# An attention stage with the output product in sixteen units over all four groups, and every engine's order rewritten

## The chip, the core and the metric

The kernel runs on one core of one Trainium2 chip. The metric is device time in microseconds of one execution, the median of three runs. The core has a matrix engine (TensorE, PE in the rows, with its weight loads as PEld), VectorE (DVE), ScalarE (ACT), GpSimd (POOL) and SyncE (SP), which mostly issues DMA. Each engine runs its own instruction stream in order, and they meet through semaphores.

## The reference, cut to what matters

One layer of a diffusion trunk: modulated projections, windowed grouped-query attention with a sink logit, a residual LayerNorm, a routed mixture of 16 experts and a second LayerNorm. The change lies in attention and the first LayerNorm alone:

```python
def attend_block(start):
    ...
    s_loc = jnp.where(valid, s_loc, NEG_INF)
    s_ctx = jnp.einsum("bqhgd,bchd->bhgqc", qb, kc).astype(jnp.float32)
    sinks = jnp.broadcast_to(sink_logit, s_ctx.shape[:-1] + (1,))
    p = jax.nn.softmax(jnp.concatenate([s_ctx, s_loc, sinks], axis=-1), axis=-1).astype(v.dtype)
    return (jnp.einsum("bhgqc,bchd->bqhgd", p[..., :n_ctx], vc)
            + jnp.einsum("bhgqk,bkhd->bqhgd", p[..., n_ctx:n_ctx + span], vb))
...
x = layer_norm(DEEPNORM_ALPHA * x + g1 * y, ln1_g[i], ln1_b[i])      # y = heads @ w_o
f = expert_choice_ffn(x * (1 + sc2) + sh2, moe_router[i], ...)       # router logits of every token
```

There are 2048 tokens, 16 heads of 64 in 4 groups that share keys and values, a window of 128 tokens to each side (384 keys), 256 context keys and one sink.

## The kernel before, in words

`attention` (line 545) works on 16 tiles `i` of 128 tokens, and in each on 4 groups `g` of 4 heads. All engines walk the same (i, g) steps; a step is called a group below. Work on one (tile, group) is spread over successive steps:

- In its own step the four scores S0 to S3 (`scores`, line 965): two 384-column products with the window's keys, two 128-column mask products (lines 975 and 976), two 256-column products with the context keys and a 1-column product for the sink (line 980), into one of two PSUM slots `ps_s`. DVE takes the maximum (line 872) and ACT the exponential (line 780); a slot is free once its exponential is done.
- One step later POOL multiplies the probabilities by the inverse of their sum (line 740).
- Two steps later five times T, P, L: T (line 990) transposes four 128x128 blocks into one of two PSUM banks `ps_pt`; ACT copies the high part `pt_hi` (line 788), DVE takes the remainder `pt_lo` (line 886); P and L (lines 1003, 1006) multiply both with the values into `ps_o`. T may overwrite a bank once `pt_lo` of two T before is done.
- Three steps later ACT copies the lower half of `ps_o` to `o_low` (line 808) and DVE adds it into `o_sum` (line 895). Only then may the next P0 start on `ps_o`.

The output product with w_o is split into 16 units (two halves of 8) of three 512-column products each (line 1018) into the bank `ps_y`. Before, all of them stand in steps g = 3 (half 0) and g = 0 (half 1), eight each; `o_hi` (line 822) and `o_lo` (POOL, line 746) are made once for each tile from all 1024 columns. The bank `ps_y` also takes the transposed tokens (line 1032, called X here) in g = 1, and the router logits (line 1040, R) and their transpose (line 1046, Y) in g = 2.

The orders are written by hand: `ORDER` for PE and DVE, `ORDER_ACT` for ACT, the same for every g. For tile 0 ACT also fetches w_o in four pieces into the one buffer `wo_raw` (each DMA waits until the piece before is split) and makes `wo_hi` (line 773) at the end of each group; DVE makes `wo_lo` (line 864) at the end of its group, and after the fourth runs `prepare_rows`, eight operations. POOL's part for a tile is LayerNorm: `rstd`, `z` (line 734), `t_out` (lines 752, 754) and `r_out` (lines 757, 759).

Of the kernel before, what the change touches and what calls it, by code (L numbers as in the profile page):

```python
# [544 lines left out]
def attention(nc, d, io, scratch, const, k_ctx, v_ctx, aff):  # L545
# [3 lines left out]

    SLOT = 2 * BANK  # L550
# [5 lines left out]
    LG = BANK // 2  # L556
    HP = d.H // 2

    with ExitStack() as ctx:
# [27 lines left out]
        mask = sb("mask", [P, 3, P], BF16)  # L587
# [11 lines left out]
        rstd = sb("rstd", [P, 1])  # L599
        lg_t = sb("lg_t", [d.E, P])  # L600
# [9 lines left out]
        rows_loaded, rows_mid, rows_ready = sem("rows_loaded"), sem("rows_mid"), sem("rows_ready")  # L610
# [20 lines left out]
        def run(eng, body, ahead=0):  # L631

            for i in range(3):
                body(i)
            with eng.Fori(3, NT - 1) as i:
# [15 lines left out]
        ORDER_ACT = (("T", 0), ("S", 0), ("T", 1), ("T", 2), ("S", 1), ("T", 3), ("S", 2), ("T", 4), ("S", 3))  # L651

        UNITS = {place: k for k, place in enumerate((("T", 2), ("P", 1), ("S", 2), ("L", 1),
                                                     ("L", 2), ("P", 3), ("L", 3), ("L", 4)))}

        def shift(i, g, steps):

            return i + (g + steps) // G, (g + steps) % G

        @block.sync
        def _(sp):
# [1184 lines left out]
```

## Time and profile before

| | us |
|---|---|
| median of 3 runs | 3643.97 (3643.18 to 3644.67) |
| the profiled execution's own time | 3644.52 |
| its span | 3642.8 |
| PE busy | 3433.2 (94%) |
| DVE busy | 2050.1 (56%) |
| ACT busy | 1499.9 (41%) |
| POOL busy | 867.1 (24%) |

The span has three large parts: the projections up to about 434 us, attention from 447.8 us (its first matmul) to about 1335 us, and after a short routing stage the experts from about 1400 us to the end. A PE matmul's record begins when it starts and lasts until its modelled end, so that records overlap; the distance from one start to the next is what an instruction costs in a dense stream. The number in square brackets is time in which the engine had nothing running, and behind the arrow what it waited for.

### The profile page before, as it was taken

How to read it: one execution, taken by the hardware profiler on the slowest of the kernel's cores; microseconds unless marked ns; L12 is line 12 of the kernel's file. 1: busy time of each engine (PE TensorE's matmuls, PEld its weight loads, DVE VectorE, ACT ScalarE, POOL GpSimd, SP SyncE). 2: the span in 40 equal slices, each digit the busy share in tenths (PEclk: the TensorE clock that was granted, in tenths of full speed). 3: DMA queues.
4: the chain of work that ended last, by engine and by line, in shares of the span. 5: the costliest groups of instructions: out<-in, count | busy, mean ns of one | idle time of the engine just before them, and what ended most of it. 6: DMA issues, size and time to landing. Idle time of an engine off the chain costs nothing.

```text
span 3642.8 us, 48743 instructions
## 1 busy us (share of the span) xinstructions
PE 3433.2 (94%) x17312; PEld 2755.1 (76%) x17312; DVE 2050.1 (56%) x2364; ACT 1499.9 (41%) x1836; POOL 867.1 (24%) x652
## 2 busy tenths in 40 slices
PE   4999779999999957999999999999999999999997
PEld 1888657777777736888888888888888888888885
DVE  2556466666666645555555555555555555555666
ACT  1222255555555512443343443443343433433442
POOL 2343124555555630000000000000000000000556
PEclk8999889999999978999999999999999999999999
DMA  7354532333333334566566566566566566566774
GB/s 244 121 177 150 189 106 84 100 94 96 98 100 93 96 118 139 185 207 208 182 208 199 176 209 202 184 207 207 185 207 197 180 209 198 184 207 203 248 271 144
DMA packets 340680, 620.61 MB, mean 170 GB/s; under 512 B 18276, under 2 KB 104324, under 8 KB 338564
## 3 DMA queue, kind: packets, MB, share of 16 engines
q1 hardware_dynamic: 313640, 569.69, 46.0%
q0 software_dynamic: 10080, 36.97, 4.4%
q10 hardware_dynamic: 16896, 13.11, 1.2%
q8 instruction: 39, 0.64, 0.1%
q14 instruction: 25, 0.20, 0.0%
HBM read 545.64 MB, written 74.09 MB: 170 GB/s over the span
## 4 chain that ended last, share of the span: by engine, by line
PE 57%; DVE 2%; POOL 1%; ACT 1%; issue 1%; DMA 0%; POOLq 0%; DVEq 0%; ACTq 0%
PE ps_a L1750 27%; PE ps_b L1750 27%; PE ps_et L1691 2%; DVE w_lo L1118 1%; POOL rstd L1447 0%; ACT w_hi L1115 0%; PE ps_i L1681 0%; DVE stats L1578 0%; DMA xg<-tok_scr,index 0%; POOL tile L1453 0%; DMA spare<-res_scr,index_near 0%; POOL tile L1451 0%; POOL spare L1451 0%; POOL spare L1453 0%; DVE y L1601 0%
## 5 line engine op out<-in xcount | busy, mean ns | idle before, releaser
L1118 DVE TENSOR_TENSOR w_lo<-raw,w_hi 128x2048 fp32r<-128x2048 f32 x384 | 896.7, 2335 | 971.1 <-ACT w_hi L1115 971.1
L1115 ACT ACTIVATE w_hi<-raw 128x2048 fp32r<-128x2048 f32 x384 | 735.6, 1916 | 1275.3 <-PE ps_a L1750 676.6
L1519 POOL DMA_INDIRECT res_scr<-y,index_out x30 | 67.0, 2233 | 1604.3 <-DVE y L1572 1484.8
L1750 PE MATMUL ps_b<-w_hi,xt_hi 128*128 128x512 f32 x1024 | 402.7, 393 | 0.0
L1750 PE MATMUL ps_a<-w_hi,xt_hi 128*128 128x512 f32 x1024 | 400.2, 391 | 0.0
L1750 PE MATMUL ps_b<-w_hi,xt_lo 128*128 128x512 f32 x1024 | 399.4, 390 | 0.0
L1750 PE MATMUL ps_b<-w_lo,xt_hi 128*128 128x512 f32 x1024 | 399.2, 390 | 0.0
L1750 PE MATMUL ps_a<-w_hi,xt_lo 128*128 128x512 f32 x1024 | 398.9, 390 | 0.0
L1750 PE MATMUL ps_a<-w_lo,xt_hi 128*128 128x512 f32 x1024 | 398.4, 389 | 0.0
L886 DVE TENSOR_TENSOR pt_lo<-ps_pt,pt_hi 128x512 fp32r<-128x512 f32 x320 | 219.2, 689 | 154.1 <-ACT pt_hi L788 152.1
L740 POOL TENSOR_SCALAR prob<-prob,inv 128x641 f32<-128x641 f32 x256 | 201.2, 808 | 345.4 <-DVE inv L879 345.4
L788 ACT ACTIVATE pt_hi<-ps_pt 128x512 fp32r<-128x512 f32 x320 | 191.0, 598 | 208.1 <-PE ps_pt L990 204.3
L872 DVE TENSOR_REDUCE neg_max<-ps_s 128x1 f32<-128x641 f32 x256 | 209.7, 819 | 118.2 <-PE ps_s L980 117.9
L780 ACT ACTIVATE prob<-ps_s,neg_max 128x641 f32<-128x641 f32 x256 | 203.2, 794 | 139.9 <-DVE neg_max L872 139.8
L1750 PEld LDWEIGHTS ps_a<-w_hi,xt_lo 128*128 128x128 f32 x1024 | 192.2, 188 | 40.4
L1750 PEld LDWEIGHTS ps_b<-w_hi,xt_lo 128*128 128x128 f32 x1024 | 192.2, 188 | 40.3
L1750 PEld LDWEIGHTS ps_a<-w_lo,xt_hi 128*128 128x128 f32 x1024 | 192.3, 188 | 39.8
L1750 PEld LDWEIGHTS ps_a<-w_hi,xt_hi 128*128 128x128 f32 x1024 | 192.2, 188 | 39.7 <-DVE xt_lo L1392 0.2
L1750 PEld LDWEIGHTS ps_b<-w_lo,xt_hi 128*128 128x128 f32 x1024 | 192.4, 188 | 39.1
L1750 PEld LDWEIGHTS ps_b<-w_hi,xt_hi 128*128 128x128 f32 x1024 | 192.4, 188 | 38.8
L1750 PE MATMUL ps_a<-w_hi,ht_hi 128*128 128x512 f32 x512 | 205.4, 401 | 0.0
L1750 PE MATMUL ps_b<-w_hi,ht_hi 128*128 128x512 f32 x512 | 203.8, 398 | 1.2 <-DVE w_lo L1118 1.2
(237 smaller groups left out, 6396.1 us busy)
## 6 DMA issues: line engine op xcount, KB each, us to landing
raw<-in_moe_w SPq DMA_DIRECT2D x192, 2048.0 KB, 7.9
k_in<-kt_scr SPq DMA_DIRECT2D x64, 384.0 KB, 4.2
ada_raw<-in_ada_w SPq DMA_DIRECT2D x16, 1024.0 KB
qt_scr<-qt_out SPq DMA_DIRECT2D x16, 1024.0 KB, 4.6
q_in<-qt_scr SPq DMA_DIRECT2D x64, 256.0 KB, 3.6
v_in<-v_scr SPq DMA_DIRECT2D x64, 192.0 KB, 3.7
ada_raw<-in_ada_w SPq DMA_DIRECT2D x4, 2048.0 KB, 17.4
x_in<-in_x SPq DMA_DIRECT2D x16, 512.0 KB, 5.7
```

The costliest lines, as they stand in the source:

```text
L740: last = pool.tensor_scalar(prob[pg][:, h, :], prob[pg][:, h, :], inv[pg][:, h:h + 1], 1.0, ALU.mult, ALU.mult)
L780: act.activation(prob[g][:, h, :], ps_s[h % 2][:, W0:C1 + 1], ACT.Exp, bias=neg_max[g % 2][:, h:h + 1], accum_out=total[g][:, h:h + 1]).th ...
L788: act.activation(pt_hi[b][:], ps_t[b][:], ACT.Copy).then_inc(pt_hi_done, 1)
L872: dve.tensor_reduce(neg_max[g % 2][:, h:h + 1], ps_s[h % 2][:, W0:C1 + 1], AX_X, ALU.max, negate=True).then_inc(maxed, 1)
L886: dve.tensor_tensor(pt_lo[b][:], ps_t[b][:], pt_hi[b][:].bitcast(F32), ALU.subtract).then_inc(pt_lo_done, 1)
L1115: eng.activation(self.w_hi[b][:], src, ACT.Copy).then_inc(self.w_hi_done, 1)
L1118: eng.tensor_tensor(self.w_lo[b][:], src, self.w_hi[b][:].bitcast(F32), ALU.subtract).then_inc(self.w_lo_done, 1)
L1519: pool.indirect_dma_start(scratch["res"], bass.IndirectOffsetOnAxis(ap=index_out[s][:], axis=0), y[:, s, :], None, compute_op=ALU.add).the ...
L1691: last = pe.transpose(bank[:, k, s * P:(s + 1) * P], source(s, k), const["ident"][:])
L1750: last = pe.matmul(acc[:, s, :], x[:, k0 + k, rows], w[b][:, k, :], start=(first and k == 0 and i == 0), stop=(stop and k == KH - 1 and i ...
```

## The change

The output product's sixteen units are spread: three in g = 0, three in g = 1, five each in g = 2 and g = 3 (half 0 in g = 1 and 2, half 1 in g = 3 and 0). So `o_hi` and `o_lo` are made chunk by chunk, 256 columns for each group, and the LayerNorm of a tile moves by a step. Tokens (X), logits (R) and their transpose (Y) no longer use `ps_y`, but the two banks of the transposed probabilities, in a ring with the T's (`RING`, `bank_free`). PE, ACT, DVE and POOL each have one list for every g. In the lists A is `o_low`, J the join into `o_sum`, C the split of a chunk, H and V `pt_hi` and `pt_lo`, E the exponential, M the maximum, I the inverse, N on POOL the normalising, G and D the gating and adding of `ps_y`, N on DVE the variance, and Z, T, R on POOL the three parts of LayerNorm.

A score's two mask products become one of 256 columns, and the sink's 1-column product stands ahead of it. In tile 0 `wo_lo` moves from DVE to POOL, ahead of POOL's normalising; `prepare_rows` shrinks to three DVE operations spread over three groups and four ACT copies; the first w_o piece is fetched only when the first queries and keys are in. For the last tile the LayerNorm goes to ACT and DVE instead of POOL.

```diff
-        ORDER = (("S", 0), ("T", 0), ("S", 1), ("T", 1), ("P", 0), ("L", 0), ("T", 2), ("P", 1), ("S", 2), ("L", 1),
-                 ("T", 3), ("P", 2), ("L", 2), ("T", 4), ("P", 3), ("S", 3), ("L", 3), ("P", 4), ("L", 4))
-
-
-        ORDER_ACT = (("T", 0), ("S", 0), ("T", 1), ("T", 2), ("S", 1), ("T", 3), ("S", 2), ("T", 4), ("S", 3))
-
-
-        UNITS = {place: k for k, place in enumerate((("T", 2), ("P", 1), ("S", 2), ("L", 1),
-                                                     ("L", 2), ("P", 3), ("L", 3), ("L", 4)))}
...
+        ORDER = (words("S0 T0 T1 S1 O5 P0 T2 L0 S2 P1 L1 O6 T3 O7 P2 T4 L2 S3 P3 X0 L3 X1 P4 L4"),
...
+                 words("T0 S0 S1 T1 P0 O3 T2 O4 L0 S2 P1 L1 T3 S3 P2 L2 T4 P3 O5 O6 P4 O7 L3 L4"),
...
+        ORDER_DVE = (words("M0 J0 I0 V0 V1 V2 M1 M2 G0 V3 V4 M3 D0 N0"),
...
+        ORDER_POOL = (words("C0 N0 Z0"),
+                      words("N0 T0 C0"),
...
+        RING = [(g, w) for g in range(G) for w in ORDER[g] if w[0] in "TXRY"]
+        BANK_OF = {place: k % 2 for k, place in enumerate(RING)}
+        assert len(RING) == KB * G + 4
...
+            def split_wo(n):
+                cols = slice(n * WOC, (n + 1) * WOC)
+                pool.wait_ge(wo_hi_done, n + 1)
+                pool.tensor_tensor(wo_lo[:, :, cols], wo_raw[:], wo_hi[:, :, cols].bitcast(F32),
+                                   ALU.subtract).then_inc(wo_lo_done, 1)
+
+            def normalise(i, g):
+                pool.wait_ge(inverted, 4 * i + g + 1)
+                apart(pool, const["carried"])
+                for h in range(HG):
+                    last = pool.tensor_scalar(prob[g][:, h, :], prob[g][:, h, :],
+                                              inv[g][:, h:h + 1], 1.0, ALU.mult, ALU.mult)
+                last.then_inc(normed, 1)
...
             def body(i):
                 for g in range(G):
...
+                    if isinstance(i, int) and i == 0:
+                        split_wo(g)
+                    ni, ng = shift(i, g, -1)
+                    ci, cg = shift(i, g, -3)
+                    for what, n in ORDER_POOL[g]:
+                        if what == "N" and tile(ni):
+                            normalise(ni, ng)
...
                 for part in range(2):
                     pe.matmul(s[:, W0:W1], q[:, h, :], k[:, part, :], start=(part == 0), stop=False)
-                left = 2 if isinstance(i, int) and i == 0 else 0
-                right = 2 if isinstance(i, int) and i == NT - 1 else 1
-                pe.matmul(s[:, W0:W0 + P], const["ident_bf"][:], mask[:, left, :], start=False, stop=False)
-                pe.matmul(s[:, W1 - P:W1], const["ident_bf"][:], mask[:, right, :], start=False, stop=True)
+                column = HG * g + h
+                pe.matmul(s[:, C1:C1 + 1], ones[:], sink_key[:, column:column + 1], start=True, stop=True)
+                variant = {0: 1, NT - 1: 2}.get(i, 0) if isinstance(i, int) else 0
+                pe.matmul(s[:, W0:W1].rearrange("p (b n) -> p b n", n=P)[:, 0:3:2, :], const["ident_bf"][:],
+                          mask[:, variant], start=False, stop=True)
                 for part in range(2):
-                    pe.matmul(s[:, W1:C1], q[:, h, :], k_ctx[:, g, part, :], start=(part == 0), stop=(part == 1))
-                column = HG * g + h
-                last = pe.matmul(s[:, C1:C1 + 1], ones[:], sink_key[:, column:column + 1], start=True, stop=True)
+                    last = pe.matmul(s[:, W1:C1], q[:, h, :], k_ctx[:, g, part, :], start=(part == 0), stop=(part == 1))
                 last.then_inc(scored, 1)
 
-            def turn(i, g, j):
...
+            def bank_free(i, place):
+
+                k = RING.index(place)
+                for _ in range(len(RING)):
+                    i, k = (i, k - 2) if k >= 2 else (i - 1, k - 2 + len(RING))
+                    g, (what, n) = RING[k]
+                    pi, pg = shift(i, g, -2)
+                    if what == "T" and tile(pi):
+                        pe.wait_ge(pt_lo_done, KB * (4 * pi + pg) + n + 1)
+                        return
+                    if what != "T" and tile(i - 3):
+                        done, count = {"X": (tt_moved, 2 * (i - 3) + n + 1), "R": (lg_moved, i - 2),
+                                       "Y": (lg_expd, i - 2)}[what]
+                        pe.wait_ge(done, count)
```

On PE, in tile 2, one group that has no unit of the output product before (the loop body's groups g = 1 and 2 read the same): `ps_pt` is T, `ps_o` is P and L, `ps_s` a score.

```order
743 L990 MATMUL ps_pt<-ident,prob 128x128 x4
744 L1003 MATMUL ps_o<-pt_hi,v_in 128x512
745 L1006 MATMUL ps_o<-pt_lo,v_in 128x512
746 L990 MATMUL ps_pt<-ident,prob 128x128 x4
747 L1003 MATMUL ps_o<-pt_hi,v_in 128x512
748 L972 MATMUL ps_s<-k_in,q_in 128x384 x2
749 L975 MATMUL ps_s<-mask,ident_bf 128x128
750 L976 MATMUL ps_s<-mask,ident_bf 128x128
751 L978 MATMUL ps_s<-k_ctx,q_in 128x256 x2
752 L980 MATMUL ps_s<-sink_key,ones 128x1
```

After, in the same tile, from the two T at the start of g = 0 on; `ps_y` is a unit of the output product.

```order
651 L1129 MATMUL ps_pt<-ident,prob 128x128 x8
652 L1100 MATMUL ps_s<-k_in,q_in 128x384 x2
653 L1102 MATMUL ps_s<-sink_key,ones 128x1
654 L1104 MATMUL ps_s<-mask,ident_bf 128x2x128
655 L1107 MATMUL ps_s<-k_ctx,q_in 128x256 x2
656 L1157 MATMUL ps_y<-wo_hi,o_hi 128x512
657 L1157 MATMUL ps_y<-wo_lo,o_hi 128x512
658 L1157 MATMUL ps_y<-wo_hi,o_lo 128x512
659 L1142 MATMUL ps_o<-pt_hi,v_in 128x512
660 L1129 MATMUL ps_pt<-ident,prob 128x128 x4
```

Between the T's and the first P there now stand a score and a unit, and the score ends in 256-column products instead of the 1-column one.

On POOL, at the start of attention, before (`prob` is the normalising, four instructions for each group):

```order
66 L720 AFFINE_SELECT mask<-mask 128x128
67 L722 AFFINE_SELECT mask<-mask 128x128
68 L740 TENSOR_SCALAR prob<-prob,inv 128x641 x24
69 L746 TENSOR_TENSOR o_lo<-o_sum,o_hi 128x1024
70 L740 TENSOR_SCALAR prob<-prob,inv 128x641 x12
```

and after:

```order
68 L763 AFFINE_SELECT mask<-mask 128x128 x2
69 L769 TENSOR_TENSOR wo_lo<-wo_raw,wo_hi 128x8x256 x2
70 L776 TENSOR_SCALAR prob<-prob,inv 128x641 x4
71 L769 TENSOR_TENSOR wo_lo<-wo_raw,wo_hi 128x8x256
72 L776 TENSOR_SCALAR prob<-prob,inv 128x641 x4
73 L769 TENSOR_TENSOR wo_lo<-wo_raw,wo_hi 128x8x256
74 L776 TENSOR_SCALAR prob<-prob,inv 128x641 x4
75 L788 TENSOR_TENSOR o_lo<-o_sum,o_hi 128x256 x2
```

The normalising of each of the first three groups now stands behind a `wo_lo` that waits for `wo_hi` of the same step.

## Rows read from the trace of the kernel before

**Rows 1.** Busy time in two stretches: start:end, length, then each engine, clock, DMA.

```profile
495.00:520.00 25.00, 13.46 (x73) 9.94 (x72) 17.83 (x24) 9.25 (x17) 3.14 (x4) 0.73 0.16 40
...
700.00:800.00 100.00, 96.43 (x594) 74.22 (x593) 66.33 (x117) 57.81 (x124) 54.70 (x46) 1.00 0.33 100
```

**Rows 2.** PE's waits from 560 to 1200 us: total us, times, longest.

```profile
PE ps_o L1003 <- DVE o_sum L895: 10.1, 35, 0.4
```

**Rows 3.** Timeline of PE: start, us, instruction; the router logits of two tiles.

```profile
681.80 1.92 PE L1040 MATMUL ps_y<-tt,router 128*16 128x128 f32 x16
...
1247.64 1.92 PE L1040 MATMUL ps_y<-tt,router 128*16 128x128 f32 x16
```

**Rows 4.** Timeline of PE in a dense group of the loop.

```profile
660.61 0.52 PE L972 MATMUL ps_s<-k_in,q_in 128*128 128x384 f32 x2
...
661.42 0.48 PE L1018 MATMUL ps_y<-wo_hi,o_hi 128*128 128x512 f32 x1
661.74 0.39 PE L1018 MATMUL ps_y<-wo_lo,o_hi 128*128 128x512 f32 x1
661.97 0.40 PE L1018 MATMUL ps_y<-wo_hi,o_lo 128*128 128x512 f32 x1
...
664.03 0.60 PE L990 MATMUL ps_pt<-ident,prob 128*128 128x128 f32 x4
664.38 0.47 PE L1018 MATMUL ps_y<-wo_hi,o_hi 128*128 128x512 f32 x1
```

**Rows 5.** Timeline of ACT, DVE and PE around T, P and L.

```profile
664.67 0.60 ACT L788 ACTIVATE pt_hi<-ps_pt 128x512 fp32r<-128x512 f32 x1 [0.22 <-PE ps_pt L990]
...
665.30 0.69 DVE L886 TENSOR_TENSOR pt_lo<-ps_pt,pt_hi 128x512 fp32r<-128x512 f32 x1 [0.90 <-ACT pt_hi L788]
...
693.68 0.49 PE L1003 MATMUL ps_o<-pt_hi,v_in 128*128 128x512 f32 x1 [0.39 <-DVE o_sum L895]
694.22 0.50 PE L1006 MATMUL ps_o<-pt_lo,v_in 128*128 128x512 f32 x1
```

**Rows 6.** Chain that ended last: start, us; 1-column products in the experts stage.

```profile
1422.05 0.79 PE ps_i L1681 x32
```

**Rows 7.** Timelines of PE, ACT and DVE at the start of attention.

```profile
447.80 0.98 PE L972 MATMUL ps_s<-k_in,q_in 128*128 128x384 f32 x2 [13.63 <-DMA k_in<-kt_scr]
...
467.64 1.90 ACT L773 ACTIVATE wo_hi<-wo_raw 128x2048 fp32r<-128x2048 f32 x1
...
467.87 1.09 PE L990 MATMUL ps_pt<-ident,prob 128*128 128x128 f32 x4
...
469.57 2.29 DVE L864 TENSOR_TENSOR wo_lo<-wo_raw,wo_hi 128x2048 fp32r<-128x2048 f32 x1 [2.76 <-ACT wo_hi L773]
...
510.21 0.76 PE L1003 MATMUL ps_o<-pt_hi,v_in 128*128 128x512 f32 x1 [11.28 <-DVE o_sum L895]
```

**Rows 8.** Timeline of POOL in the loop.

```profile
677.07 3.78 POOL L734 TENSOR_SCALAR z<-z,mean_var,rstd 128x1024 f32<-128x1024 f32 x1 [0.22 <-POOL rstd L731]
681.61 3.14 POOL L740 TENSOR_SCALAR prob<-prob,inv 128x641 f32<-128x641 f32 x4 [0.76 <-DVE inv L879]
686.05 2.39 POOL L746 TENSOR_TENSOR o_lo<-o_sum,o_hi 128x1024 fp32r<-128x1024 f32 x1 [1.30 <-ACT o_hi L822]
688.41 2.38 POOL L752 TENSOR_TENSOR t_out<-z,row_tg 128x1024 f32<-128x1024 f32 x1
```

**Rows 9.** Timelines of PE and DVE at the end of attention.

```profile
1272.71 0.47 PE L1003 MATMUL ps_o<-pt_hi,v_in 128*128 128x512 f32 x1 [0.74 <-DVE o_sum L895]
...
1296.78 0.51 PE L1018 MATMUL ps_y<-wo_hi,o_hi 128*128 128x512 f32 x1 [3.08 <-POOL o_lo L746]
...
1307.13 0.50 PE L1018 MATMUL ps_y<-wo_hi,o_hi 128*128 128x512 f32 x1 [2.95 <-DVE z L912]
...
1314.57 0.69 DVE L912 TENSOR_TENSOR z<-ps_y,row_g 128x512 f32<-128x512 f32 x1 [6.04 <-PE ps_y L1018]
...
1326.85 1.12 PE L1032 MATMUL ps_y<-ident,t_out 128*128 128x128 f32 x4 [4.64 <-POOL t_out L754]
```

More of the change, by code:

```diff
@@ L629, in attention, with run @@
         block = ctx.enter_context(nc.Block())
-        def run(eng, body, ahead=0):
-            for i in range(3):
+        def run(eng, body):
+            for i in range(4):
                 body(i)
-            with eng.Fori(3, NT - 1) as i:
+            with eng.Fori(4, NT - 1) as i:
                 body(i)
@@ L735, in body @@
-                    pi, pg = shift(i, g, -1)
-                    if tile(pi):
-                        pool.wait_ge(inverted, 4 * pi + pg + 1)
-                        apart(pool, const["carried"])
-                        for h in range(HG):
-                            last = pool.tensor_scalar(prob[pg][:, h, :], prob[pg][:, h, :],
-                                                      inv[pg][:, h:h + 1], 1.0, ALU.mult, ALU.mult)
-                        last.then_inc(normed, 1)
-                    if g == 2 and tile(i - 1):
-                        pool.wait_ge(o_hi_done, i)
-                        wait(pool, y_summed, 2 * (i - 1))
-                        pool.tensor_tensor(o_lo[:], o_sum[:], o_hi[:].bitcast(F32), ALU.subtract).then_inc(o_lo_done, 1)
@@ L823, in body @@
-                    if g == 2 and tile(t):
-                        act.wait_ge(lg_maxed, t + 1)
-                        act.activation(lg_exp[:], ps_y[:, LG:LG + d.E], ACT.Exp, bias=lg_max[:],
-                                       accum_out=lg_sum[:]).then_inc(lg_expd, 1)
+                    ci, cg = shift(i, g, -3)
+                    for what, n in ORDER_ACT[g]:
+                        if what == "A" and tile(ci):
+                            lower(ci, cg)
+                        if what == "C" and tile(ci):
+                            split_o(ci, cg)
+                        if what == "E" and tile(i):
+                            exp(i, g, n)
+                        if what == "H" and tile(pi):
+                            part(pi, pg, (g, ("T", n)), n)
+                        if what == "X" and tile(t):
+                            move_tt(t, n)
+                        if what == "M" and tile(t):
+                            move_logits(t, (g, ("R", 0)))
+                        if what == "Z" and tile(t):
+                            exp_logits(t, (g, ("Y", 0)))
@@ new lines, in body @@
+                        if what == "N" and tile(i - 2):
+                            variance(i - 2)
+                        if what == "Z" and tile(i - 3):
+                            max_logits(i - 3, (g, ("Y", 0)))
+                        if what == "F" and tile(i - 3):
+                            affinities(i - 3)
+                    if isinstance(i, int) and i == 0 and g > 0:
+                        prepare_rows(g - 1)
+                    if isinstance(i, int) and i == LAST + 2 and g == 0:
+                        last_tile()
@@ L986, in turn @@
+            def turn(i, g, place, j):
                 if j == 0:
                     pe.wait_ge(normed, 4 * i + g + 1)
[L988 removed]
                 for h in range(HG):
[L990 removed]
+                    last = pe.transpose(ps_t[BANK_OF[place]][:, h, :], prob[g][:, h, j * P:(j + 1) * P], const["ident"][:])
                 last.then_inc(turned, 1)
```

361 lines of the change are left out of this document (213 added, 148 removed).

## The prediction

> **What bounds the kernel now.** I first read the busy times by stretch. In the middle of attention PE is busy 96% of the time at full clock, DVE 66%, ACT 58%, POOL 55% [rows 1]. So PE sets the pace and the others have room. Next, the distance between the same instruction in two tiles: the router logits stand at 681.80 and 1247.64 us, eleven tiles apart, so a tile takes 51.44 us [rows 3]. The largest wait of PE sums to 10.1 us in 640 us [rows 2], 0.8 us a tile, which looks like little to win. But a matmul's record runs to its modelled end, so short stands are covered by it, and the distances of starts are the better measure.
>
> In a dense group [rows 4] a 512-column matmul costs 0.23 us (661.74 to 661.97; 661.42 to 661.74 is 0.32, as it follows a score). Four transposes cost 0.36 (664.03 to 664.38), a score 0.81 (660.61 to 661.42), and what follows a score or transposes costs 0.09 or 0.08 more, as its weights were not covered. The work of a tile: 48 output matmuls and 40 probability matmuls at 0.23, 20.2 us; 20 T at 0.44, 8.8; 16 scores at 0.90, 14.4; two X at 0.44, 0.9; logits and their transpose 2.1 (1.92 [rows 3] and a fifth). Sum 46.4. So 5.0 us of each tile are stands. Where: after T's start `pt_hi` starts at 0.64 and `pt_lo` at 1.27, which ends at 1.96 [rows 4, 5]. The groups without output units have just scores, 0.8 us each, to put between, and P0 also waits for `o_sum`: 693.68 after 0.39 of waiting, and then 0.54 to L0 in place of 0.23 [rows 5]. In the groups with eight units nothing stands, since they fill it.
>
> **The change, part by part.**
>
> Spreading the units. Every group now has 2.1 to 3.5 us of work that depends on nothing recent. I laid the durations of the rows onto the new lists, group by group (`pt_hi` 0.60, `pt_lo` 0.69 [rows 5], maximum and exponential 0.8 to 0.9). g = 0 sums to 10.6 us of PE work, g = 1 to 11.8, g = 2 and 3 to 11.1 each, 44.6 in all with the cheaper score below. T to its own P is over 1.29 us nearly everywhere. Two stands are left: T2 of g = 0 waits 0.25 for `pt_lo` of T0, as DVE has M0, J0 and I0 ahead of it, and L0 of g = 3 waits 0.37 (J0 and M0 ahead of V0). Several others meet with 0.1 us to spare, so I add 0.4: 1.0 of stands for 5.0 before. Bounds: 0 (all hidden) and 3.5 (the in-order lists of DVE, some 10 us of work in the 11 of g = 0 and g = 3, pass each delay on).
>
> The score. It loses one of seven matmuls, with the same 1537 columns. A 512-column matmul costs 0.213 for its columns at 2.4 GHz and 0.017 beyond. With the same surcharge the new score is two of 384 columns (0.355), one 1-column at 0.025 (32 such in 0.79 us [rows 6]), three of 256 (0.37): 0.75, perhaps 0.77 with a load behind the sink, and its successor's weights are covered by a 256-column matmul in place of a 1-column one. So 0.13 less than 0.90, 16 times: 2.1 us a tile. Bounds: 0, and 0.22 a score (3.5 a tile), when only the columns are left.
>
> Here a rule of the Trainium skill speaks against it: "TensorE: Matmul & The Clock Gate", section "Wait — 56ns, not 53.3ns?", has warm matmuls start N/2.4 ns and 2.5 ns apart, so that one matmul fewer of equal columns is worth 2.5 ns a score, 0.6 us in the kernel. By that rule the old score would be 0.66 us; the trace has 0.81 and 0.09 behind it, and the sum goes by the rows.
>
> X, R and Y in the probabilities' banks. No instruction more; X loses its wait for `ps_y`, R needs `pt_lo` of a T some 3 us back. Cost 0, hidden by R's neighbours; without that cover 1 us a tile (one `pt_lo`). `o_lo` and `o_hi` in quarters: POOL pays 0.6 for each chunk (2.39 in all as before [rows 8]), ACT's fixed costs rise by some 0.3 a tile, off the path.
>
> So a full tile takes 46.4 - 2.1 + 1.0 = 45.3, that is 6.1 less. From the first P of (tile 1, g = 0) at 510.21 to that of (tile 16, g = 0) at 1272.71 it is 762.5 us [rows 7, 9]: 13 full tiles (668.7) and the thinner tiles 1 and 2 (93.8). These lack X and R, tile 1 also half of the output product; by the same lists 42 each, 84. Middle: 13 x 6.1 + 9.8 = 89 us gained.
>
> The start. `wo_lo` on POOL costs twice the 2.39 us of `o_lo` [rows 8] for twice the columns, 4.8 (2.29 on DVE), and it stands ahead of the normalising that T0 waits for. `wo_lo` in turn waits for `wo_hi`, made after the last exponential of the step. So from the last exponential of g = 1 (467.64 [rows 7]; I take it unchanged, since the next piece of w_o also waits for POOL) it is 1.9 + 4.8 + 3.1 = 9.8 us to T0 of g = 2, at 477.4 in place of 467.87, and PE's scores stand behind T0. Then T0, S0, S1 and T1 at the lower clock take 4.4, so P0 comes 14 us after that exponential; before it was 1.9 + 2.3 + ACT's 0.6 and gaps, 5.5. Loss 8.5, and the same again for g = 3. In the third (tile 1, g = 0) PE stood 11.28 us before P0 for DVE's `wo_lo` and `prepare_rows` [rows 7]; now about as long for POOL: gain 0.8. Start: 16 us lost. The first score, which waited 13.63 for `k_in` beside the w_o transfer, comes some 2 us sooner, but the chain hangs on POOL: nothing counted. Bounds: 0 and 25 (each new stand also lowers the clock; it was 0.73 in a stretch with 11 us of stand [rows 1]).
>
> The end. From the P at 1272.71 to X of the last tile it was 54.1 us [rows 9], with stands of 3.08, 2.95 and 4.64 and sixteen units after the last P. Now half 0 of the last tile stands in steps with P's. Sum: rest of g = 0, 7; g = 1, 9.3; g = 2, five units and 1.3 of waits, 4.8; a wait for POOL's `r_out` of tile 14 (`z` 3.8, `t_out` 4.8, `o_lo`, `r_out` 4.8 in a row [rows 8]), 3.9; eight units of 0.7, 5.6; at the lower clock for some, 0.8. 31.4. Then gate, add, statistics and rstd as before 3.4, the shift 0.4, ACT 1.1, two half operations of DVE of 0.7 and gaps 1.5: 37.8. Gain 16 (bounds 8 and 22).
>
> **Sum.** -89 + 16 - 16 = -89 us. Against the profiled execution's 3644.5 that is 3555.5; the median is 0.5 lower, so I say 3555.
>
> **Rivals.**
>
> 1. The columns alone count. If the score's surcharge does not hang on the number of matmuls, or the strided output of the 256-column mask product costs it again, 2.1 us a tile come back: 16 x 2.1 = 34, so 3589. For it: the mask's records stand 0.07 and 0.03 apart, less than their columns. Against: the 0.09 behind each score goes in any case.
> 2. The lists lock. DVE fills most of g = 0 and 3, one late M delays E, that the next score, and each group keeps 0.9 us of stand: 3.5 a tile in place of 1.0, 14 x 2.5 = 35, 3590. For it: five meetings with 0.1 us to spare. Against: a delay in one group is caught in g = 1, where R gives DVE 1.9 us.
> 3. The start does not lose. If POOL is quicker than twice 2.39, or w_o is split sooner, the 16 us shrink, and with fewer stands than I add the time is 3535. Against: the POOL list has the normalising behind `wo_lo`, plainly.
> 4. Slower than before: POOL's chain. From D and the variance at the end of g = 0, POOL must do rstd and `z` (4.6), N (3.1), `t_out` (4.8) and the chunk (0.6), 13.1 us, before unit O4 of g = 2, 14.1 us later. If it is late, PE stands in each tile. From 6.4 us late a tile (89/14) the gain is gone; at 7.5 it is 14 x 7.5 = 105, 3660. For it: 1 us of slack, POOL in order. Against: POOL has 29 us of work in 45, and all its rows here are steady.
>
> **How the numbers follow.** Forecast 57%; its own range is 3538 to 3575 (the stands 0.4 to 2 a tile, start 8 to 22). Rival 1 10%, rival 2 14%, rival 3 13%, rival 4 6%. The range from 3530 to 3594 takes in the first three rivals near their values and leaves 2 in 10 for worse mixtures and the fourth. Below 3636 (0.2%, about what can be told from no change, is 7 us) lies all but rival 4 and a piece of 2: faster 0.93, same 0.01, slower 0.06.
>
> **What would show it.** Right: logits of two tiles 45.3 us apart; score to successor 0.75 to 0.78 with no 0.32 behind it; PE standing three times about 10 us behind a POOL normalising in tiles 0 and 1; X of the last tile some 38 us after the first P of tile 16. Wrong: a tile over 47 us with PE waits on `pt_lo` or on an exponential (rival 2), a score still near 0.90 (rival 1), PE waiting on `o_lo` at O4 of g = 2 (rival 4).

## The result and the profile after

The kernel after took 3594.73 us (median of 4 runs, 3592.9 to 3597.35), the kernel before 3644.32 beside it (4 runs, 3643.18 to 3644.68). The ratio is 0.9864 with a 95% interval of 0.985 to 0.9877. So it is faster, but by 50 us instead of the 89 forecast, and 3594.7 lies just outside the range of 3530 to 3594 (two of the four runs lie inside it).

The page of after, its span and busy times:

```profile
span 3595.6 us, 48323 instructions
PE 3364.2 (94%) x17056; PEld 2718.3 (76%) x17056; DVE 2068.0 (58%) x2360; ACT 1518.7 (42%) x1889; POOL 884.3 (25%) x704
```

The two stretches of [rows 1]:

```profile
495.00:520.00 25.00, 11.50 (x61) 8.73 (x60) 10.09 (x16) 11.08 (x18) 8.49 (x6) 0.72 0.29 92
700.00:800.00 100.00, 96.02 (x610) 76.08 (x609) 74.33 (x125) 62.85 (x138) 60.27 (x55) 1.00 0.33 100
```

PE's waits from 560 to 1200 us (total, times, longest), as in [rows 2]:

```profile
PE ps_o L1145 <- DVE pt_lo L991: 22.4, 26, 1.7
PE ps_y L1157 <- POOL o_lo L788: 0.7, 1, 0.7
```

More work stands in 100 us of the middle than before (610 PE rows for 594), and PE's largest wait has grown, from 10.1 us on `o_sum` to 22.4 on `pt_lo`, with single waits of 1.7 us where the longest had been 0.4.

The logits, answering [rows 3]:

```profile
676.67 1.92 PE L1177 MATMUL ps_pt<-tt,router 128*16 128x128 f32 x16
...
1150.37 1.92 PE L1177 MATMUL ps_pt<-tt,router 128*16 128x128 f32 x16
```

They are ten tiles apart: 47.37 us a tile, 4.07 less than 51.44. The forecast had 45.3.

Where the time went, between the marks of [rows 7, 9]. The timelines of PE and DVE after have the first P of (tile 1, g = 0), the first P of (tile 16, g = 0), and the last affinities (F):

```profile
529.94 0.45 PE L1142 MATMUL ps_o<-pt_hi,v_in 128*128 128x512 f32 x1
1231.29 0.47 PE L1142 MATMUL ps_o<-pt_hi,v_in 128*128 128x512 f32 x1
1287.00 0.23 DVE L1013 TENSOR_SCALAR aff<-lg_exp,lg_inv 128x16 f32<-128x16 f32 x1
```

Before, the last F stood at 1335.60. So the start lost 19.7 us (510.21 to 529.94; forecast 16), the middle gained 61.2 (762.5 to 701.35; forecast 89), and the end gained 7.2 (62.9 to 55.7; forecast 16). Sum 48.7; the two profiled executions are 47.2 apart. Against the forecast of 89 some 40 us are missing: 28 in the middle, 9 at the end, 4 at the start.

**What stands in the middle.** The timelines of DVE, POOL and PE of after in one g = 2. F takes 2.33 to 2.49 us in 13 of the 16 tiles, always beside `r_out`, and 0.23 in the last three:

```profile
881.99 0.15 DVE L1011 RECIPROCAL lg_inv<-lg_sum 128x1 f32<-128x1 f32 x1
882.21 2.41 POOL L816 TENSOR_TENSOR r_out<-z,row_rg 128x1024 f32<-128x1024 f32 x1
882.32 2.33 DVE L1013 TENSOR_SCALAR aff<-lg_exp,lg_inv 128x16 f32 x1 [0.17 <-DVE lg_inv L1011]
884.56 1.54 DVE L977 TENSOR_REDUCE neg_max<-ps_s 128x1 f32<-128x641 f32 x2
884.75 0.39 PE L1145 MATMUL ps_o<-pt_lo,v_ctx 128*128 128x512 f32 x1
886.03 0.67 DVE L991 TENSOR_TENSOR pt_lo<-ps_pt,pt_hi 128x512 fp32r<-128x512 f32 x1
886.76 0.51 PE L1145 MATMUL ps_o<-pt_lo,v_ctx 128*128 128x512 f32 x1 [1.62 <-DVE pt_lo L991]
```

F multiplies 16 columns and takes 0.23 us when POOL does nothing beside it (the row at 1287.00). Here it takes 2.33 and ends with POOL's `r_out`: 882.32 + 2.33 = 884.65, 882.21 + 2.41 = 884.62. Two maxima and a `pt_lo` stand behind it in DVE's list. They keep their own durations (1.54 for two, 0.67) beside POOL's next instruction, the second half of `r_out`; they only start late. PE gets from one `pt_lo` product to the next in 2.01 us instead of 0.23.

### The profile page after: what moved, and what is told of

The parts are those of the page before. It is cut to its first block, busy times and chain, and to the rows that moved or that the text cites. A ratio compares the mean times of both kernels' runs of the same rounds, so it can differ in the third digit from the quotient of the medians.

```text
span 3595.6 us, 48323 instructions
## 1 busy us (share of the span) xinstructions
PE 3364.2 (94%) x17056; PEld 2718.3 (76%) x17056; DVE 2068.0 (58%) x2360; ACT 1518.7 (42%) x1889; POOL 884.3 (25%) x704
## 4 chain that ended last, share of the span: by engine, by line
PE 58%; DVE 2%; POOL 1%; ACT 1%; issue 1%; DMA 0%; POOLq 0%; DVEq 0%; ACTq 0%
PE ps_a L1890 28%; PE ps_b L1890 28%; PE ps_et L1831 2%; DVE w_lo L1258 1%; POOL rstd L1587 0%; PE ps_i L1821 0%; ACT w_hi L1255 0%; DVE stats L1718 0%; DMA xg<-tok_scr,index 0%; POOL tile L1593 0%; DMA spare<-res_scr,index_near 0%; POOL tile L1591 0%; POOL spare L1591 0%; POOL spare L1593 0%; DVE y L1741 0%
## 5 line engine op out<-in xcount | busy, mean ns | idle before, releaser
L1129 PE MATMUL ps_pt<-ident,prob 128*128 128x128 f32 x1280 | 189.0, 277 | 33.1 <-POOL prob L776 30.5
```

Source lines behind the costliest of these rows:

```text
L1129: last = pe.transpose(ps_t[BANK_OF[place]][:, h, :], prob[g][:, h, j * P:(j + 1) * P], const["ident"][:])
```

## Experiments

Each is the kernel after with the edit shown, unless said otherwise; times are medians, seven to nine runs of before stood beside them, at 3644.8 to 3645.8 (one, at 3646.5, beside the two runs with added operations, which are not in the table: one run each, 3572.70 and 3572.63). Runs of one kernel lie 2 to 9 us apart (the widest are those of before beside "F later", 3643.80 to 3653.03), so a difference of medians of 2 or 3 us shows nothing. A ratio is to before. A tile is worked out from the logits' rows as above.

| run | us | logits at, tiles | a tile | PE's waits, 630 to 1144.7 |
|---|---|---|---|---|
| after | 3594.73 | 676.67, 1150.37, 10 | 47.37 | 20.1 `pt_lo` |
| F later | 3572.99 | 720.11, 1130.09, 9 | 45.55 | 2.2 |
| F, accumulator form | 3570.51 | 673.36, 1128.09, 10 | 45.47 | 2.2 |
| F beside normalising | 3570.78 | 676.32, 1085.29, 9 | 45.44 | 2.3 |
| old score | 3612.88 | 680.96, 1164.44, 10 | 48.35 | 11.6 |
| sink last | 3607.92 | 680.18, 1159.50, 10 | 47.93 | 14.2 |
| two masks | 3602.16 | 678.15, 1155.86, 10 | 47.77 | 15.5 |
| before, new score | 3629.18 | 676.98, 1132.12, 9 | 50.57 | 23.3 (before: 14.2) |
| POOL: N first | 3576.46 | | as after | |
| `wo_lo` on DVE | 3577.01 | | as after | |
| other start | 3570.43 | | as after | |
| other end | 3594.90 | | as after | |
| all repairs | 3541.57 | 646.84, 1102.63, 10 | 45.58 | 2.2 |

**F moved.** Theory: POOL's instruction holds F, and PE's stand follows. Rival: DVE's list is full (rival 2 of the prediction).

```diff
-words("J0 M0 V0 M1 I0 V1 V2 V3 F0 M2 M3 V4"),
-words("J0 M0 V0 V1 G0 V2 I0 M1 V3 M2 M3 V4 D0")
+words("J0 M0 V0 M1 I0 V1 V2 V3 M2 M3 V4"),
+words("J0 M0 V0 V1 G0 V2 F0 I0 M1 V3 M2 M3 V4 D0")
```

> The changed kernel with one DVE entry moved: F (two operations, the affinities) from g = 2, where it runs beside POOL's r_out and takes 2.33 us instead of 0.23, to g = 3 ahead of the inverse I, where POOL has nothing to do. Theory 1 (F is held up by POOL's instruction, and all of PE's stand of about 1.7 us at L1 of g = 2 follows from it): F 0.23, PE's distance from one Pl to the next there back to some 0.25, a tile 47.37 - 1.7 = 45.7 us, 14 tiles times 1.7 = 24 less, so about 3571. Theory 2 (DVE's list is full around the group's end, F is only where the delay shows): POOL's next work holds something else or M and V are late anyway, a tile stays above 47 and the time is 3590 to 3597. Theory 3 (F's own two operations, wherever they stand, cost 0.4): 3595 as well.

The time is 3572.99 (ratio to before 0.9796, 0.978 to 0.9812), 21.7 below after; the tile 45.55. The groups of DVE's lines from 560 to 1150 us, first of after and then of this run (count, busy, mean ns):

```profile
L1013 DVE TENSOR_SCALAR aff<-lg_exp,lg_inv 128x16 f32 x10 | 23.3, 2335 | 1.7 <-DVE lg_inv L1011 1.7
```

```profile
L1013 DVE TENSOR_SCALAR aff<-lg_exp,lg_inv 128x16 f32 x10 | 2.3, 234 | 1.7 <-DVE lg_inv L1011 1.7
```

DVE has the same entries as in after, one of them elsewhere, so a full list was not the cause.

**F in its place, in another form.** Same engine, same neighbours, only the operation's form differs.

```diff
-                  None, ALU.mult).then_inc(aff_done, 1)
+                  None, ALU.mult, op1=ALU.add, accum_out=aff_sum[:]).then_inc(aff_done, 1)
```

> The changed kernel with F where it was, on the same engine, beside the same r_out, but in the form of the same DVE operation that also writes a sum to a spare column. Theory 1b (any DVE operation that reads SBUF is held by POOL's instruction): F still 2.3, time 3595. Theory 2 (position alone): 3595, with F short but PE standing as before.

3570.51 (0.9792, 0.9776 to 0.9808). The timelines of DVE and POOL of this run:

```profile
871.45 0.23 DVE L1014 TENSOR_SCALAR_CACHE_REDUCE aff<-lg_exp,lg_inv 128x16 f32 x1 [0.19 <-DVE lg_inv L1012]
871.61 0.08 DVE L1014 DVE_READ_ACCUMULATOR aff<-lg_exp,lg_inv 128x1 f32 x1
```

```profile
871.32 2.40 POOL L817 TENSOR_TENSOR r_out<-z,row_rg 128x1024 f32<-128x1024 f32 x1
```

F starts 0.13 us into `r_out` and takes 0.23. So neither POOL's being busy as such nor F's place costs anything; the plain form of the operation does, beside `r_out`.

By the Trainium skill, "SBUF — State Buffer", section "Who interferes with whom", DVE's plain copies and scalar operations can enter a mode that takes the ports shared with GpSimd, for the whole instruction, and the form that also writes an accumulator cannot. The trace agrees: 2.33 against 0.23 us.

**F beside the normalising**, whose operations on POOL have one tensor as input and last 0.8 us.

```diff
+words("J0 M0 V0 V1 G0 V2 I0 M1 F0 V3 M2 M3 V4 D0")   # g = 3; out of g = 2
```

> The changed kernel with F moved to g = 3 behind the inverse and one maximum, so that it meets POOL's normalising (four operations of 0.81) instead of r_out (2.4). DVE stands 1.4 us there. Theory 1 (DVE's plain f32 operation waits for the end of the one POOL instruction that runs): F takes 0.3 to 1.0 instead of 2.33, the stand covers it, a tile 45.6, 3571 to 3575. Theory 1c (it waits until POOL is idle): F up to 2.5, V3 late by 1, a tile 46.3 to 46.8, 3583 to 3590. Rival (only two-input operations of POOL hold it, the normalising has one): F 0.23, 3573.

3570.78, F 0.23. That met my rival and not theory 1, but F started at 883.64, some 0.07 us before the first of the four normalising operations ended, so the run could not tell the two. Two more could, with small DVE operations at three places of each tile of "F moved":

```diff
-words("J0 V0 M0 V1 I0 M1 V2 M2 V3 M3 V4 Z0"), words("J0 M0 V0 M1 I0 V1 V2 V3 M2 M3 V4"),
+words("J0 V0 Q0 M0 V1 I0 M1 V2 M2 Q1 V3 M3 V4 Z0"), words("J0 M0 V0 M1 I0 V1 Q2 V2 V3 M2 M3 V4"),
+    if what == "Q":
+        dve.tensor_scalar(spare_out[n][:], spare_in[:], 1.0, None, ALU.mult)
+        # second run: dve.tensor_tensor(spare_out[n][:], spare_in[:], spare_in2[:], ALU.add)
```

> The kernel of the run with F moved to g = 3, plus three small DVE operations in each tile that compute nothing the output needs: the same form as F (f32, 128x16, SBUF to SBUF, one input), one in g = 1 while POOL makes z (a one-input operation of 3.8 us), one in g = 1 while POOL makes t_out (two inputs, 2.4 us), one in g = 2 during the normalising (one input, four of 0.8). Read are their durations alone. Theory A (only a POOL operation with two SBUF inputs holds up F's form): 0.23, 1.5 to 2.0, 0.23. Theory B (any POOL operation holds it to that operation's end; F beside the normalising met the gap between two by chance): 1.5 to 2.8, 1.5 to 2.0, 0.3 to 0.7. Theory B is what a rule of the Trainium skill says (SBUF - State Buffer, Who interferes with whom).

> The same with the three small DVE operations as additions of two SBUF inputs, 128x16. In the start of attention a two-input DVE operation and the normalising stretched each other (3.74 and 4.12 instead of 1.3 and 3.14). Theory A (two inputs against two inputs only): 0.2, 1.5 to 2.0, 0.2. Theory B (any POOL operation that reads SBUF): all three held, 1.5 to 2.8, 1.5 to 2.0, 0.3 to 0.7.

The timelines of DVE and POOL of the first (the second has 0.17, 0.71 and 0.54 at the same places):

```profile
857.38 0.16 DVE L1086 TENSOR_SCALAR spare_out<-spare_in 128x16 f32<-128x16 f32 x1
862.46 0.72 DVE L1086 TENSOR_SCALAR spare_out<-spare_in 128x16 f32<-128x16 f32 x1
870.44 0.55 DVE L1086 TENSOR_SCALAR spare_out<-spare_in 128x16 f32<-128x16 f32 x1
```

```profile
856.25 3.78 POOL L801 TENSOR_SCALAR z<-z,mean_var,rstd 128x1024 f32<-128x1024 f32 x1 [0.22 <-POOL rstd L796]
862.35 0.81 POOL L778 TENSOR_SCALAR prob<-prob,inv 128x641 f32<-128x641 f32 x1
863.11 2.40 POOL L810 TENSOR_TENSOR t_out<-z,row_tg 128x1024 f32<-128x1024 f32 x1
870.15 0.81 POOL L778 TENSOR_SCALAR prob<-prob,inv 128x641 f32<-128x641 f32 x1 [1.49 <-DVE inv L989]
```

The second operation was meant for `t_out`, but began before it, met the last normalising piece and ended with it (862.46 + 0.72 = 863.18; 862.35 + 0.81 = 863.16), the third likewise with the first piece (870.99; 870.96). In one tile near the end the second did meet `t_out`, 1.25 us after its start, and took 1.14 (1.12 in the second run), to its end. So a one-input POOL operation holds them too, to its own end, and theory A falls.

The first operation looks free beside `z`, one input and 3.78 us long: 0.16 us. But in all eleven tiles where it took 0.16 or 0.17 it started 1.1 to 1.4 us after `z`. In the four other tiles it started earlier, 0.55 to 0.91 us after `z`, and took 0.29 to 0.66. The same two timelines have the earliest:

```profile
584.53 0.66 DVE L1086 TENSOR_SCALAR spare_out<-spare_in 128x16 f32<-128x16 f32 x1
583.98 3.79 POOL L801 TENSOR_SCALAR z<-z,mean_var,rstd 128x1024 f32<-128x1024 f32 x1 [0.22 <-POOL rstd L796]
```

584.53 + 0.66 is 1.21 us after `z` began, and in the other three tiles the operation ended 1.20 or 1.21 us after it as well; the second run has the same four tiles and the same 1.21. So `z` holds DVE too, but only in its first 1.2 us. Theory B as I wrote it is right that `z` holds and wrong on how long. For comparison, an estimate: the normalising takes 0.81 for 641 columns, which would be 1.3 for the 1024 of `z`. Why `z` lets go there and lasts 2.6 us longer (it has two scalars a partition, a subtraction and a product) stays open.

The same section of the Trainium skill has DVE operations with two SBUF inputs held by any GpSimd instruction that reads SBUF, the one-input form by any at all, and the ports held for the whole instruction. Beside the normalising, `t_out` and `r_out` the trace agrees; beside `z` it agrees for 1.21 us of 3.78 and differs behind that, and there the measurement stands.

**The score.** Four runs: the old score in the new kernel, its two halves apart, and the new score in the old kernel.

```diff
 # old score: both edits below
-pe.matmul(s[:, C1:C1 + 1], ones[:], sink_key[...], start=True, stop=True)      # sink last: moved behind
 ...                                                                            # the context products
-pe.matmul(s[:, W0:W1].rearrange(...)[:, 0:3:2, :], const["ident_bf"][:], mask[:, variant], ...)
+pe.matmul(s[:, W0:W0 + P], const["ident_bf"][:], mask[:, variant, 0, :], ...)  # two masks
+pe.matmul(s[:, W1 - P:W1], const["ident_bf"][:], mask[:, variant, 1, :], ...)
```

> The changed kernel with the old score: two 128-column mask products, the sink's 1-column product last. Theory 1 (PE is the bound and a score now takes 0.165 us less to its successor, 0.74 against 0.90): a tile 2.6 us longer, 50.0, in all 16 x 2.6 = 42 more, 3637. The forecast's term (0.13 less each): 33 more, 3628. Rival (PE's stands set the tile, so that score work is absorbed by them): 0 to 15 more, 3595 to 3610.

> The changed kernel with one 256-column mask product, but the sink's 1-column product last again. The old score as a whole cost 0.98 us a tile and 18.1 in all here. Theory 1 (the gain is the order: weights of the next instruction load behind a 256-column product instead of a 1-column one): nearly all comes back, a tile 48.1 to 48.4, 3608 to 3613. Theory 2 (the gain is the merging, one instruction and one weight load fewer): under 0.3 a tile, 3595 to 3599. The forecast's term had about 0.09 of 0.13 a score on the order: 3606 to 3608.

> The changed kernel with two 128-column mask products again, the sink's product still ahead of them. The other half of the score's change. Theory 1 (order): a tile 47.4 to 47.6, 3595 to 3598. Theory 2 (merging): a tile 48.1 to 48.4, 3608 to 3613. By the forecast's split, 0.04 a score: 3600 to 3603. A rule of the Trainium skill (TensorE: Matmul & The Clock Gate, Wait - 56ns, not 53.3ns?), by which one matmul fewer of equal columns is worth 2.5 ns, stands with Theory 1 for this run: 0.6 us.

> The kernel before with the new score alone: one 256-column mask product, the sink's column ahead of it. Putting the old score into the changed kernel cost 18.1 us, of which a tile's period shows 0.98 and its stands gave way by 0.7, so the score's work is 1.7 a tile, 0.11 a score. Theory 1 (PE's work bounds the old layout too): 16 x 1.7 = 27 less than before, 3617. Theory 2 (the old layout's stands, 10 us in ten tiles, take part of it back as the new one's did): 3625 to 3635. Rival (the score's old cost lay beside other work): 3644.

Old score: 18.2 us more than after (ratio 0.9905, 0.9889 to 0.9922), not 42 and not 33. PE's timeline of after and of "two masks", a score and the two products behind it at the same place in the list:

```profile
902.98 0.51 PE L1100 MATMUL ps_s<-k_in,q_in 128*128 128x384 f32 x2
903.72 0.40 PE L1142 MATMUL ps_o<-pt_hi,v_in 128*128 128x512 f32 x1
903.95 0.39 PE L1145 MATMUL ps_o<-pt_lo,v_in 128*128 128x512 f32 x1
```

```profile
715.25 0.51 PE L1100 MATMUL ps_s<-k_in,q_in 128*128 128x384 f32 x2
716.04 0.39 PE L1142 MATMUL ps_o<-pt_hi,v_in 128*128 128x512 f32 x1
716.27 0.39 PE L1145 MATMUL ps_o<-pt_lo,v_in 128*128 128x512 f32 x1
```

From a score's start to the next product it is 0.74 us in after and 0.79 to 0.80 with two masks, and 0.23 to the one behind in both. With the sink last it is 0.76 and then 0.32 (the timeline of "sink last": 669.35, 670.11, 670.43), with the old score 0.81 and 0.32, as in before. So the new score saves 0.16, 0.10 by the order and 0.06 by merging, 2.6 us a tile.

The old score costs much less than that. The tile grows by 0.98, while PE's waits in some 11 tiles fall by 20.1 - 11.6 = 8.5, 0.8 a tile; the rest I put down to stands too short to show as waits, which no row shows. By the tile's growth more than half of the work is absorbed. In the old kernel it is the same from the other side: the tile shrinks by 0.87 (51.44 to 50.57), the waits grow by 9.1 in ten tiles, and the kernel gains 16.1 of 3645.3 (0.9956, 0.9939 to 0.9973). Theory 2 of the last run holds. The halves: sink last 13.2 more, two masks 7.4, together 20.6 for 18.2. The order is worth two thirds, merging one third, about as the forecast had split it (0.09 and 0.04). No run has the old score in the kernel with F moved, where less is left to absorb it.

"Two masks" adds one matmul and no columns to a score, 256 in all, and takes 7.4 us, 29 ns each, or some 60 ns by the starts. By the Trainium skill, "TensorE: Matmul & The Clock Gate", section "Wait — 56ns, not 53.3ns?", a matmul costs 2.5 ns beyond its columns; as an estimate from that, it would be 0.6 us in all. The runs do not bear that out here, and the measurement decides. The second mask product also has a weight load of its own, so the runs do not tell what the matmul costs from what the load costs.

**The start.** POOL's list with the normalising first; `wo_lo` back on DVE; and ACT splitting each piece a group later.

```diff
 # POOL, tile 0: N first
-                    if isinstance(i, int) and i == 0:
-                        split_wo(g)
 ...
                         if what == "R" and tile(i - 2):
                             residual(i - 2)
+                    if isinstance(i, int) and i == 0:
+                        split_wo(g)
 # other start: besides, ACT, behind E1 of groups 1 to 4, and POOL behind its list there
+                                split_wo(4 * i + g - 1)
 # and ACT at the end of groups 1 to 3, in place of its head
+                            load_wo(g)
```

> The changed kernel with POOL's wo_lo piece of tile 0 behind the normalising in each of the first four groups instead of ahead of it. Theory (PE's three stands of 12.3, 9.5 and 8.7 us in tiles 0 and 1 come from POOL's order): T0 of g = 2 need not wait for wo_hi and wo_lo of that group, which are 5 to 8 us; the stands at T0 together fall from 30 to about 12, and the first P of (1, g = 0) comes 10 to 18 us earlier: 3577 to 3585. Rival (ACT's wait for the w_o piece ahead sets the pace whatever POOL does first): ACT still waits for wo_lo of the piece before, the stand only moves from T0 to a score, gain 0 to 4, 3591 to 3595.

> The changed kernel with wo_lo of tile 0 back on DVE at the end of each group, as before, everything else new. POOL's order alone gave 18.3 back with the operation of 4.5 us. Theory 1 (the loss is the normalising queued behind wo_lo, not the engine): 3574 to 3580, as in that run. Theory 2 (POOL's 4.5 against DVE's 2.3 counts as well, since ACT waits for wo_lo at the head of three groups): 3 x 2.2 = 6 to 7 below it, 3568 to 3572. Rival (on DVE it holds up M and V, which the new lists have no room for): 3585 or more.

> The changed kernel with another start: each w_o piece is split by ACT one group later (behind the second exponential), the next piece is fetched at that group's end, and POOL makes wo_lo behind the normalising. In the run with only POOL's order changed (3576.5) ACT still stood 5.1, 3.2 and 5.1 us for wo_lo at the head of the groups and PE 11.8, 6.2 and 6.0 behind it. Theory (the rest of the start's loss is ACT waiting for the w_o piece in front of its exponentials and pt_hi): the scores' stand falls from 11.8 to under 3, the other two to under 2, 15 to 20 us below 3576.5: 3557 to 3562. Rival (the first groups are bound by DVE and by keys and values arriving, ACT's stands are cover): 0 to 5 below, 3571 to 3577.

N first: 3576.46 (0.9806, 0.9789 to 0.9822), 18.3 below after. PE's waits from 440 to 530 us, of after and of this run:

```profile
PE ps_pt L1129 <- POOL prob L776: 30.5, 3, 12.3
PE ps_s L1100 <- ACT prob L867: 12.9, 3, 11.8
```

```profile
PE ps_s L1100 <- ACT prob L867: 13.4, 4, 11.8
PE ps_o L1142 <- ACT pt_hi L874: 7.2, 3, 6.2
PE ps_o L1142 <- DVE o_sum L1000: 6.8, 2, 6.0
```

The 30.5 us behind POOL are gone, some 13 of them come back as other waits, and the first P of (1, g = 0) stands at 509.91, where it was before the change. With `wo_lo` on DVE, 2.3 us instead of 4.5, the time is 3577.01: the engine is not what counts, the order is, and the 6 us that I gave the faster engine do not show in the time (the first P comes 2.4 us sooner, at 507.48). The other start brings 3570.43, 6 below N first, though less than the 15 to 20 expected. The scores' stand falls from 11.8 to 2.4 and the first P comes at 499.71, but the middle is 5 us longer (706.3 for 701.35), all of it in tile 1; PE's wait for the last `wo_lo` there is 1.7 us of it, and the rest is not traced.

**The end.** POOL's last `r_out` waits for `t_out`, and the last tile's LayerNorm stands behind the logits of the tile before on ACT and DVE.

```diff
+                if isinstance(t, int) and t == LAST:
+                    pool.wait_ge(t_done, NT + 1)
 ...
-                    if isinstance(i, int) and i == LAST + 2 and g == 0:
+                    if isinstance(i, int) and i == LAST + 2 and g == 1:      # last_norm, last_tile
```

> The changed kernel with two edits at the end of attention: POOL's r_out of the last tile waits for DVE's t_out of it, and the last tile's LayerNorm stands behind the logits of the tile before in ACT's and DVE's lists. Theory (the last X waits 6.9 us on an exponential queued behind the last tile's work, and t_out takes 2.7 and 2.8 us instead of 0.7 because POOL runs r_out beside it): t_out's four pieces 0.7 each, the last X 3 to 5 us earlier, 3590 to 3592. Rival A (the chain goes by DVE and ACT in order whatever stands first, and r_out then ends later than the logits): 3594 to 3597. Rival B (t_out is slow by itself, its four pieces have two inputs in SBUF): no change in their times.

DVE's timeline at the last tile, of after and of this run:

```profile
1271.48 0.69 DVE L1054 TENSOR_TENSOR t_out<-z,row_tg 128x512 f32<-128x512 f32 x1 [1.39 <-ACT z L911]
1272.21 2.71 DVE L1056 TENSOR_TENSOR t_out<-t_out,row_tb 128x512 f32<-128x512 f32 x1
1274.85 2.82 DVE L1054 TENSOR_TENSOR t_out<-z,row_tg 128x512 f32<-128x512 f32 x1
1277.70 0.69 DVE L1056 TENSOR_TENSOR t_out<-t_out,row_tb 128x512 f32<-128x512 f32 x1
```

```profile
1274.10 0.69 DVE L1056 TENSOR_TENSOR t_out<-z,row_tg 128x512 f32<-128x512 f32 x1 [1.45 <-ACT z L913]
1274.83 0.69 DVE L1058 TENSOR_TENSOR t_out<-t_out,row_tb 128x512 f32<-128x512 f32 x1
1275.44 0.69 DVE L1056 TENSOR_TENSOR t_out<-z,row_tg 128x512 f32<-128x512 f32 x1
1276.16 0.69 DVE L1058 TENSOR_TENSOR t_out<-t_out,row_tb 128x512 f32<-128x512 f32 x1
```

The four pieces take 0.69 each once `r_out` is behind them, so rival B falls. From the first P of tile 16 (1232.93) to F's end (1284.28) it is 51.35, 4.6 less than after (1231.29 to 1287.23). The total is 3594.90 and shows none of it. In the profiled execution the first P of (1, g = 0) came 1.4 us later, and a gain of 3 or 4 us is no larger than the spread of the runs. What the trace shows in the stretch, the time does not confirm.

**All repairs together** (F later, the other start, the other end).

> The changed kernel with all three repairs: F ahead of the inverse in g = 3 (21.7 less by itself), the other start, the two edits at the end. If the causes lie in different stretches and add up: 3594.7 - 21.7 - 33 to 37 - 3 to 4 = 3532 to 3537 (3547 if the new start brings no more than POOL's order alone). If a wait moves in once one is gone, 3550 or more.

3541.57 us (3538.17 to 3544.29; ratio 0.9717, 0.9701 to 0.9733), 53.2 below after and 103.7 below before, the fastest of all. Apart they brought 21.7, 24.3 and nothing measurable, 46.0, so no wait moved in where one went; together they bring 7 us more than that sum. The end is in it: from the first P of tile 16 at 1179.82 to F's end at 1230.67 it is 50.85, 5.1 less than after. The expected 3532 to 3537 is missed by 5 to 10 us, because it took the other start at 33 to 37 and that brings 24.3. Five of them are lost in tile 1, as in "other start": the middle is 682.6 us, and 677.5 with F moved alone.

## Why the prediction was wrong, step by step

- **A tile's stands, 1.0 us: wrong, the step that failed.** Laying the lists out by hand I gave each DVE operation its duration from [rows 5] and gave F none that could change; [rows 8] were read for POOL alone. F beside `r_out` costs 1.8 us a tile, 24 us of the 40 that are missing: with it away the middle is 677.5 us (first P at 529.75 and 1207.25), 85 less than before, where the forecast had 89. The trace of before had shown the collision, in two F's off the loop that I did not read against POOL's rows. Its timelines of DVE and POOL:

```profile
1294.78 1.97 DVE L903 TENSOR_SCALAR aff<-lg_exp,lg_inv 128x16 f32<-128x16 f32 x1
```

```profile
1294.38 2.34 POOL L746 TENSOR_TENSOR o_lo<-o_sum,o_hi 128x1024 fp32r<-128x1024 f32 x1 [0.30 <-ACT o_hi L822]
```

- **The rest of a tile: right in sum, in part by luck.** 45.55 without the collision, forecast 45.3. The score saves 2.6 and not 2.1, so by the same subtraction the work is 46.4 - 2.6 = 43.8 and the stands that are left are 1.7, not 1.0; the two misses nearly cancel. (The hand-laid lists summed to 44.6, the forecast's 46.4 - 2.1 to 44.3; the 0.3 between them was left.)
- **The score, 2.1 us a tile: mechanism right, size somewhat too small.** 0.74 to the successor (forecast 0.75 to 0.78) and no 0.32 behind it, 0.16 a score instead of 0.13, with order and merging in about the shares of the forecast. Exchanged alone it is worth 16 to 18 us, as stands absorb more than half; the forecast's 34 for it (rival 1) is not what one sees by taking it out.
- **The start, 16 lost: 19.7.** Three stands behind POOL, 12.3, 9.5 and 8.7 us, as forecast ("three times about 10"). T0 of g = 2 came at 483.06, not 477.4, since the last exponential, taken as unchanged at 467.64, came at 471.65: ACT stood 5.12 us at the head of the group for `wo_lo` before it could fetch the next piece. I had named that wait and counted it at nothing. Another microsecond comes from DVE's `row_tg` (timelines of POOL and DVE):

```profile
474.41 4.50 POOL L769 TENSOR_TENSOR wo_lo<-wo_raw,wo_hi 128x2048 fp32r<-128x2048 f32 x1 [8.17 <-ACT wo_hi L850]
478.89 1.79 POOL L776 TENSOR_SCALAR prob<-prob,inv 128x641 f32<-128x641 f32 x1
```

```profile
476.26 3.74 DVE L963 SCALAR_TENSOR_TENSOR row_tg<-row_rg,row_tg 128x1024 f32<-128x1024 f32 x1 [4.64 <-ACT t_out L860]
```

  `row_tg` was held by `wo_lo` to 478.91 and ran from there to 480.00, 1.09 us; the first normalising piece, issued meanwhile, took 1.79 instead of 0.81. In "N first" `row_tg` took 3.75 beside `wo_lo` alone. So the two did not stretch each other, as the text ahead of the second run with added operations has it: each waited for the other in turn.
- **The end, 16 gained: 7.2.** X of the last tile stood 47.6 us behind the first P of tile 16 (forecast 37.8). The wait for `r_out` was right (3.88 for 3.9). Missed: 3.7 us up to the last output product; and behind it `t_out` held up beside `r_out` (2.71 and 2.82 for 0.69), with the maximum of tile 14 queued behind it, 6.1 us.
- **X, R and Y in the ring at nothing, `o_lo` in time, the k_in wait: right.** PE waited 0.7 us once for `o_lo` in the loop, so rival 4 did not happen.
- **Rival 2** matched in time (3590) and in the sign that I had set for it (a tile over 47, waits on `pt_lo`), and is still wrong: the list had room once one 16-column operation stood elsewhere. Its sign did not name what held the list.

## What to carry to other kernels

When work on DVE or POOL is moved, lay the two engines' rows side by side and look at what each operation meets, not only at its own duration. A tiny DVE operation that works from SBUF to SBUF can last until the POOL operation that it meets ends, and everything behind it in the list waits; the maxima and `pt_lo`, which read PSUM, kept their durations. Where such an operation must stay, another form of it may cost nothing. A sign that only says which engine is late doesn't tell a full list from one held operation; the longest single row in the list does.

## What the runs showed of the hardware

- DVE's plain f32 scalar operation of 16 columns took 0.23 us alone, 2.33 beside POOL's `r_out`, 0.72 and 0.55 beside normalising pieces of 0.81, and each ended with the POOL instruction. The form with an accumulator took 0.23 in the middle of `r_out`.
- Not expected: beside POOL's `z` of 3.78 us the same operation was held only until 1.21 us after the start of `z` (0.66, 0.39, 0.36 and 0.29 in four tiles), and took 0.16 or 0.17 when it started 1.1 to 1.4 us after it (eleven tiles).
- Two-input DVE operations in SBUF are held likewise: `t_out` 2.71 and 2.82 instead of 0.69 beside `r_out`, `row_tg` 3.74 beside `wo_lo`. POOL can wait too: a normalising piece that met the running `row_tg` took 1.79 instead of 0.81.
- DVE operations that read PSUM are not held: `pt_lo` (one input in PSUM, one in SBUF) took 0.66 to 0.69 and a maximum 0.79 to 0.83, beside every POOL operation of the loop and beside none.
- A 1-column matmul as the last of a score costs PE more than the same one ahead of 256-column products, at unchanged columns: 0.10 us a score by the starts (0.76 and 0.32 behind it for 0.74 and 0.23). In the time it is 13.2 us in 256 scores, 52 ns each, as part of it is absorbed by stands (PE's waits fell from 20.1 to 14.2).
